# RWKV-7 layer: group norm in three spans of tokens, own outputs of four chunks as one product

### What does this kernel compute?

```python
def step(state, inp):
    r_t, w_t, k_t, v_t, a_t, b_t = inp
    sa = jnp.einsum('bhvk,bhk->bhv', state, a_t)
    state = (state * w_t[:, :, None, :] + sa[..., None] * b_t[:, :, None, :]
             + v_t[..., None] * k_t[:, :, None, :])
    return state, jnp.einsum('bhvk,bhk->bhv', state, r_t)
wkv_t, ys = lax.scan(step, wkv0.astype(f32), seq)
y = jnp.moveaxis(ys, 0, 1)
mu = jnp.mean(y, axis=-1, keepdims=True)
var = jnp.mean(jnp.square(y - mu), axis=-1, keepdims=True)
yn = ((y - mu) * lax.rsqrt(var + LNX_EPS)).reshape(B, T, D) * lnx_g + lnx_b
bonus = (jnp.sum(r * k * r_k, axis=-1, keepdims=True) * v).reshape(B, T, D)
out = ((yn + bonus) * g) @ w_o
```

### Which lines change?

Own outputs: the solved keys of a quad's four chunks are copied by ScalarE onto the diagonal blocks of a 128x128 matrix for each head (`k_diag`, zeroed once by GpSimd, filled for tokens 0 to 127 and refilled for 128 to 255), and one product over all 128 partitions replaces four of 32. Group norm: three spans of 128, 64 and 96 tokens; the means of a span are taken as soon as its chunks are through the chain; the last steps (bonus, low part) are made for channel tiles 0 to 3 of all spans first. The split of the first half of `w_o` on VectorE moves to a place before the last two `advance`. The two state transposes write to PSUM banks 4 to 7.

```diff
+        SPANS = (slice(0, P), slice(P, P + 2 * CH), slice(P + 2 * CH, T))
...
 def adds(ng, q):
-                    for g in range(4):
-                        for half in range(2):
-                            s = slot(ng, half, 4 * q + i)
-                            mm = nc.tensor.matmul(PS[half_of(half), 4 + g, 4 * N + i * CH:4 * N + (i + 1) * CH],
-                                                  v_tok[group(g), s, :], k_tok[group(g), s, N:KW],
-                                                  start=True, stop=True)
+                if q == 0:
+                    pe.wait_ge(diag_s.sem, diag_s.at(ng + 2))
+                for i in range(4):
+                    for half in range(2):
+                        s = slot(ng, half, 4 * q + i)
+                        mm = nc.tensor.matmul(PS[half_of(half), 4 + i, 4 * N:4 * N + GT], v_tok[:, s, :],
+                                              k_diag[:, s - HEADS16 * ng, :], start=True, stop=True)
...
 TensorE, the chain
             for j in range(3, 8):
                 step(j)
                 outputs(j)
-                if j == 4:
+                if j == 3:
                     pe.wait_ge(y_out.sem, y_out.at(2))
                     pe.wait_ge(scaled.sem, scaled.at(1))
-                    for c in range(C):
-                        mm = nc.tensor.matmul(PS[:, c // 4, c % 4 * P:(c % 4 + 1) * P], head_mean[:, :], y[:, c, 0:P],
-                                              start=True, stop=True)
-                    mm.then_inc(mean_s.sem, 1)
+                    means(0, 0, 4)
+                if j == 5:
+                    deviations(0, 6)
                 if j == 6:
-                    deviations(0, 6)
+                    pe.wait_ge(y_out.sem, y_out.at(4))
+                    pe.wait_ge(centred.sem, centred.at(1))
+                    means(1, 1, 8)
+            pe.wait_ge(stepped.sem, stepped.at(16))
+            spread_deviations(0, 4, 0)
             pe.wait_ge(y_out.sem, y_out.at(5))
...
+            means(2, 0, 4)
+            deviations(1, 2)
+            deviations(2, 3)
+            pe.wait_ge(mixed_s.sem, mixed_s.at(1))
             state_rows_out(0)
-            pe.wait_ge(root_s.sem, root_s.at(2))
-            spread_deviations(slice(P, T)).then_inc(spread_s.sem, 1)
-            pe.wait_ge(out_made.sem, out_made.at(1))
+            pe.wait_ge(centred.sem, centred.at(3))
+            pe.wait_ge(root_s.sem, root_s.at(3))
+            spread_deviations(1, 0, 0)
+            spread_deviations(2, 0, P)
             state_rows_out(1)
...
 GpSimd
+            pool.wait_ge(double_pe.sem, double_pe.at(4))
+            nc.gpsimd.memset(k_diag[:, :, :], 0.0).then_inc(diag_s.sem, 1)
...
 ScalarE, the quads
+            def diagonal_keys(ng):
+                act.wait_ge(k_solved.sem, k_solved.at(2 * ng + 2))
+                act.wait_ge(diag_s.sem, diag_s.at(ng + 1))
+                for g in range(4):
+                    ins = nc.scalar.activation(k_diag[group(g), :, group(g)],
+                                               k_tok[group(g), HEADS16 * ng:HEADS16 * (ng + 1), N:KW], ACT.Copy)
+                ins.then_inc(diag_s.sem, 1)
+
+            diagonal_keys(0)
             for i, (ng, q) in enumerate(quads()):
...
+                if i == 1:
+                    diagonal_keys(1)
...
 ScalarE, the norm
+            make_hi(act, w_out + 1, early=True)
+            square(0)
+            root(0)
+            square(1)
+            square(2)
+            root(1)
             state_copy(0)
+            root(2)
+            mixed_hi(0, 0)
+            mixed_hi(1, 0)
             state_copy(1)
+            for part, q in ((2, 0), (0, 1), (1, 1), (2, 1)):
+                mixed_hi(part, q)
...
 VectorE, the norm
             advance(4)
+            centre(0, slice(0, 2), 4)
             advance(5)
             finish(3, 4)
+            make_lo(dve, w_out, early=True)
             advance(6)
+            inverse_deviation(0, 6)
             advance(7)
+            centre(1, slice(1, 2), 8)
             finish(4, 6)
-            inverse_deviation(0, 6, early)
-            make_lo(dve, w_out, early=True)
...
+            gated(0)
+            centre(2, slice(0, 2), 4)
+            spread_over(0, 4, 0, 0, 2).then_inc(mixed_s.sem, 1)
+            inverse_deviation(1, 2)
+            inverse_deviation(2, 3)
+            dve.wait_ge(mixed_s.sem, mixed_s.at(1))
+            add_bonus(0, 0)
+            gated(1)
+            step(spread_over(1, 0, 0, 0, 2))
+            add_bonus(1, 0)
+            gated(2)
+            mixed_lo(0, 0)
+            step(spread_over(2, 0, P, 0, 1))
+            add_bonus(2, 0)
+            mixed_lo(1, 0)
+            step(spread_over(2, 0, P, 1, 2))
+            mixed_lo(2, 0).then_inc(in_lo.sem, 1)
+            for part in range(3):
+                add_bonus(part, 1)
+            for part in range(3):
+                ins = mixed_lo(part, 1)
+            ins.then_inc(in_lo.sem, 1)
             make_lo(dve, w_out + 1, early=True)
```

More of the change, by code:

```diff
@@ L240, in build @@
         "power_pe", "power_out", "double_pe", "double_out", "deviation", "shifted", "scaled",
-        "key_squares", "key_sums", "key_inverse", "key_root", "key_spread", "key_scaled", "modulated", "key_mixed",
+        "key_squares", "key_sums", "key_inverse", "k_diag", "key_spread", "key_scaled", "modulated", "key_mixed",
         "summed_decay", "earlier_decay", "decays", "chunk_decay", "receptance", "bonus_parts", "bonus_sums", "bonus_made",
@@ L1792, in stage_rwkv @@
          receptance, bonus_parts, bonus_sums, bonus_made, gate_pe, based_keys, load3) = (S[n] for n in (
-             "key_squares", "key_sums", "key_inverse", "key_root", "key_spread", "key_scaled", "modulated", "summed_decay",
+             "key_squares", "key_sums", "key_inverse", "root_ready", "key_spread", "key_scaled", "modulated", "summed_decay",
              "earlier_decay", "decays", "chunk_decay", "receptance", "bonus_parts", "bonus_sums", "bonus_made", "gate_pe",
@@ L1818, in stage_rwkv @@
         carry = at("carry", hi_at + 28672, [P, 8, C, KW])
+        k_diag = at("k_diag", unit(12), [P, HEADS16, P])
         carry_s = at("carry_sample", hi_at + 55296 + 8704, [P, C, KW])
@@ L2278, in stage_rwkv @@
             "y_own_out", "step_pe", "stepped", "y_pe", "y_out", "rows_pe", "rows_out", "out_pe", "out_made"))
-        tok_pe, tok_out = S["tok_pe"], S["tok_out"]
+        tok_pe, tok_out, diag_s = S["tok_pe"], S["tok_out"], S["k_diag"]
         x_copied, power_pe, power_out, double_pe, double_out = (S[n] for n in (
@@ L2285, in stage_rwkv, with by_tile @@
             "deviation", "shifted", "scaled"))
-        LATE = T - P
+        SPANS = (slice(0, P), slice(P, P + 2 * CH), slice(P + 2 * CH, T))
+        def by_tile(banks, t, per_bank):
+            w = t.stop - t.start
+            return PS[:, banks, 0:per_bank * w].rearrange("p b (i t) -> p b i t", t=w)
         w_out = first_chunk["rwkv_w_o"]
@@ L2434, in state_rows_out, with means @@
                 for c in range(C):
-                    mm = nc.tensor.transpose(PS[0:N, 2 + c // 4, c % 4 * P:(c % 4 + 1) * P],
+                    mm = nc.tensor.transpose(PS[0:N, 4 + 2 * g + c // 4, c % 4 * P:(c % 4 + 1) * P],
                                              states[(8, "s1")[g]][:, c, :], ident)
                 mm.then_inc(out_pe.sem, 1)
+            def means(part, bank, per_bank):
+                t = SPANS[part]
+                w = t.stop - t.start
+                for c in range(C):
+                    at0 = c % per_bank * w
+                    mm = nc.tensor.matmul(PS[:, bank + c // per_bank, at0:at0 + w], head_mean[:, :], y[:, c, t],
+                                          start=True, stop=True)
+                mm.then_inc(mean_s.sem, 1)
             def deviations(part, bank):
                 pe.wait_ge(squared_s.sem, squared_s.at(part + 1))
-                t = (slice(0, P), slice(P, T))[part]
+                t = SPANS[part]
                 for c in range(C):
@@ L2445, in deviations, with spread_deviations @@
                 mm.then_inc(deviation_s.sem, 1)
-            def spread_deviations(t):
+            def spread_deviations(part, bank, at0):
+                pe.wait_ge(root_s.sem, root_s.at(part + 1))
+                t = SPANS[part]
                 w = t.stop - t.start
@@ L2450, in spread_deviations @@
                     for g in range(4):
-                        mm = nc.tensor.matmul(PS[:, 4 + g, k * w:(k + 1) * w], from_head[group(g), k, :],
+                        mm = nc.tensor.matmul(PS[:, bank + g, at0 + k * w:at0 + (k + 1) * w], from_head[group(g), k, :],
                                               var[group(g), t], start=True, stop=True)
-                return mm
+                mm.then_inc(spread_s.sem, 1)
             pe.wait_ge(masked_a.sem, masked_a.at(1))
@@ L2531, in recurrence_pe @@
                 outputs(j)
-                if j == 4:
+                if j == 3:
```

(93 more changed lines are left out.)

### Where does the old version spend its time?

One profiled execution on the slowest core, in us unless ns is written; L12 is line 12 of the kernel. 1 busy time (PEld: TensorE's weight loads), 2 busy tenths in 40 slices (PEclk: granted clock), 3 DMA queues, 4 the chain that ended last, 5 costly groups with the idle time before them and its releaser, 6 DMA issues. The chain is left out here.

```text
span 1338.1 us, 25170 instructions
## 1 busy us (share of the span) xinstructions
PE 1244.9 (93%) x11246; PEld 1203.2 (90%) x11246; DVE 798.5 (60%) x829; ACT 521.4 (39%) x587; POOL 44.7 (3%) x44
## 2 busy tenths in 40 slices
PE   5999999999799999987998888799999999999998
PEld 4999999978799999977886777699999999999997
DVE  3657633679766673349879753666663356665332
ACT  4433323533643332342671623253333244333322
POOL 0100000200010000000000200010000001000000
PEclk9999999999899999997998987799999999999998
DMA  6254445442145444553341000244445533544420
GB/s 222 99 182 164 158 163 175 144 142 75 63 148 162 162 157 161 177 160 108 114 142 36 3 10 4 79 158 158 157 166 176 195 114 118 170 158 175 170 95 36
DMA packets 99242, 175.83 MB, mean 131 GB/s; under 512 B 11616, under 2 KB 18808, under 8 KB 99150
## 3 DMA queue, kind: packets, MB, share of 16 engines
q1 hardware_dynamic: 98828, 174.35, 39.4%
q10 hardware_dynamic: 322, 0.10, 0.0%
HBM read 172.11 MB, written 2.33 MB: 130 GB/s over the span
## 5 line engine op out<-in xcount | busy, mean ns | idle before, releaser
L330 DVE TENSOR_TENSOR w_lo<-raw,w_hi 128x2048 fp32r<-128x2048 f32 (+1 forms) x104 | 237.2, 2281 | 282.6 <-ACT w_hi L316 282.3
L316 ACT ACTIVATE w_hi<-raw 128x2048 fp32r<-128x2048 f32 (+1 forms) x104 | 197.5, 1900 | 313.3 <-PE PS L347 312.2
L345 PE MATMUL PS<-mlp_x_hi,w_hi 128*128 128x288 f32 x1024 | 305.1, 298 | 4.9 <-PEq L1061 3.4
L345 PE MATMUL PS<-ff_hi,w_hi 128*128 128x288 f32 x1024 | 303.2, 296 | 0.0
L346 PE MATMUL PS<-ff_hi,w_lo 128*128 128x288 f32 x1024 | 302.3, 295 | 0.0
L346 PE MATMUL PS<-mlp_x_hi,w_lo 128*128 128x288 f32 x1024 | 302.2, 295 | 0.0
L347 PE MATMUL PS<-mlp_x_lo,w_hi 128*128 128x288 f32 x1024 | 301.3, 294 | 0.0
L347 PE MATMUL PS<-ff_lo,w_hi 128*128 128x288 f32 x1024 | 301.2, 294 | 0.0
L345 PEld LDWEIGHTS PS<-mlp_x_hi,w_hi 128*128 128x128 f32 x1024 | 192.0, 187 | 7.2 <-issue 3.8
L347 PEld LDWEIGHTS PS<-ff_lo,w_hi 128*128 128x128 f32 x1024 | 192.9, 188 | 0.0
L347 PEld LDWEIGHTS PS<-mlp_x_lo,w_hi 128*128 128x128 f32 x1024 | 192.9, 188 | 0.0
(11 more groups left out here) (458 smaller groups left out, 1400.8 us busy)
## 6 DMA issues: line engine op xcount, KB each, us to landing
raw<-in_w_up SPq DMA_DIRECT2D x64, 1024.0 KB, 5.3
raw<-in_w_down SPq DMA_DIRECT2D x64, 1024.0 KB, 5.0
raw<-in_attn_w_in SPq DMA_DIRECT2D x6, 1024.0 KB, 6.0
raw<-in_attn_w_out SPq DMA_DIRECT2D x4, 1024.0 KB, 4.9
raw<-in_rwkv_w_r SPq DMA_DIRECT2D x4, 1024.0 KB, 4.8
raw<-in_rwkv_w_k SPq DMA_DIRECT2D x4, 1024.0 KB, 4.9
raw<-in_rwkv_w_v SPq DMA_DIRECT2D x4, 1024.0 KB, 4.9
raw<-in_rwkv_w_o SPq DMA_DIRECT2D x4, 1024.0 KB, 5.0
```

Of the source, the lines that this page charges most:

```text
L316: nc.scalar.activation(w_hi[:, n % SPLITS, :, 0:width], raw[:, n % RAWS, :, 0:width], ACT.Copy) \
L330: nc.vector.tensor_tensor(w_lo[:, n % SPLITS, :, 0:width], raw[:, n % RAWS, :, 0:width], w_hi[:, n % SPLITS, :, 0:width].bitcast(F32), ALU ...
L345: nc.tensor.matmul(out, hi, rhs_hi(k), start=first and k == 0, stop=False)
```

### How fast was the old version?

| what | value |
| --- | --- |
| time, median of 3 runs | 1343.69 us (1343.65 to 1344.23) |
| profiled execution, its own time | 1339.83 us |
| span of the profile | 1338.1 us |
| TensorE busy | 1244.9 us (93%) |
| VectorE busy | 798.5 us (60%) |
| ScalarE busy | 521.4 us (39%) |
| granted TensorE clock, mean | 0.966 |

### What happened to the run time?

Run time went down by 0.58%.

The changed kernel took 1334.21 us (median of 5 runs, 1331.71 to 1338.41) against 1343.65 us for the kernel before (5 runs, 1341.97 to 1344.23): ratio 0.9942, 95% interval 0.9925 to 0.9959. The profiled execution took 1331.71 us with a span of 1329.9 us, 8.2 us shorter than before.

A forecast was written before the change was run, and what follows sets the result against it. TensorE's supply was taken to bound the quads and VectorE's serial chain the group norm; 3 us less from each stretch, together about 5.7 us, gave 1343.7 to 1338 us, range 1334.5 to 1342.

The forecast's parts named there:

- The quads: First carry product to state transposes, 22.6 us: 2.4 us saved, perhaps 1.5 from gaps, about 1 given back; sum 3 less.
- a small product at 59 ns: Quads: 32 own-output products a quad at 59 ns, 1.9 us, become 1.3 us of wider ones, saving 0.6 a quad.
- The term for closed gaps: Quads: fewer instructions should close perhaps 1.5 us more of the gaps in which TensorE is starved.
- The eight block-diagonal products of a quad: Quads: eight wider products replace 32 own-output products in each quad, estimated at 1.3 us.
- the wait for ScalarE to refill the diagonal: Third quad: waiting for ScalarE's refill gives back about 1 us.
- The chain: Stretch in front of the norm: ends perhaps 0.7 us later, since the split and an extra set of means stand in it.
- The norm: Last output sum to first ready x_lo half, on VectorE: 17.6 us becomes 13.5 us.
- The count of VectorE's work: Norm: about 11.5 us of VectorE work after the last sum, at 1.22 us per 1,024 elements.
- the waits: Norm: 2 us of waits for variances and spreads, which need TensorE and ScalarE in turn.
- The weight split: The 2.23 us split leaves the norm for the slack of the chain in front.
- The way to slower, 1347 us,: Split delays state chain 2.2 us, wide products at half clock add 2.8, spans wait for each other; 0.07 slower.

### Why was the prediction right, and which of its steps were not?

The direction was right, and the point of 1338 us gave 5.7 us of a gain that was 9.4 us by the medians and 7.8 us by the ratio of 0.9942 (5.5 to 10.1). The time of 1334.21 us lies 0.3 us under the lower end of the range, 1334.5 us; set on the 1343.69 us from which the forecast started, the ratio gives 1335.9 us, inside it. The terms of the forecast (quads 2.4 + 1.5 - 1, norm 4.1, chain -0.7) add up to 6.3 us, and the 5.7 is not their sum.

The main cause of the gain is the number of instructions in the quads. With the block-diagonal own outputs alone the kernel was faster by 0.42% (interval 0.16 to 0.68%), with the new norm alone by 0.08% (interval from 0.04% slower to 0.19% faster), with both by 0.58% (0.41 to 0.75%); and with 24 single-column products added to each quad of the changed kernel, so that it had as many instructions as before, the gain was gone (0.09%, interval from 0.10% slower to 0.27% faster). What the new norm adds to the short quads is not resolved by the times, as 0.42 and 0.58% have overlapping intervals.

- **The quads, forecast 2.9 us less, measured 4.4.** The prediction priced a small product at 59 ns by its place in the stream, gaps included, counted 2.4 us of work saved at that price and 1.5 us of closed gaps beside it; it did not see that both are one thing. TensorE's busy time in the quads stayed the same (13.28 and 13.34 us), so that what was saved was idle time. Between the ends of the gaps on issue there were 255 or 256 instructions every 3.74 to 4.02 us, with one packet of the instruction queue 2.3 to 2.4 us ahead of each end. Taking out a quarter of 1,536 instructions takes out one and a half such blocks, at their mean of 3.87 us an estimate of 5.8 us; with that part of the change alone the quads measured 5.3 us less. The term for closed gaps (1.5 us) was the one too small: waits on issue fell from 6.5 to 1.0 us. The eight block-diagonal products of a quad (1.3 us forecast, 1.09 measured at full clock) and the wait for ScalarE to refill the diagonal (1 us, 1.25) were near the forecast.
- **The chain, forecast 0.7 us longer, measured 1.2 us shorter.** This step had the wrong sign. The prediction looked for the clock only as a risk of the block-diagonal products and left out what it already cost. Before, TensorE stood still for 2.12 us in the second quad, the granted clock fell to 0.50 in that gap, at 797.0 us, and it stayed there until 817.4 us, 5.3 us into the chain. Of the two levels, 2.4 and 1.2 GHz, that is the lower. The Trainium skill, page "TensorE: Matmul & The Clock Gate", names these two levels in its Part 1. The trace agrees: outside the moments of change the windows read 1.00 or 0.50, and eight block-diagonal products took 1.09 us at the one and 1.98 us at the other. After, the chain ran at 1.00 throughout and took 24.80 us. Its first four sets of products took 3.91 us for that, where they had taken 6.00, and a wait of 1.14 us for ScalarE's squares went away, as VectorE now centres the first span ahead of an output sum and not behind it; together that paid for the new set of means of 2.00 us. The kernel with the padded quads ran the same chain at a mean clock of 0.83 in 28.97 us.
- **The norm, forecast 17.6 to 13.5 us, measured 13.40.** The count of VectorE's work (11.5 us, measured 10.97) and of the waits (2, measured 2.2) was right, but it held at a clock that stayed up for the first 12 of the 13.4 us, which the prediction did not ask for. In the kernel with the new norm alone and in the one with padded quads the same norm took 14.68 and 14.80 us, and there the clock fell 5 us into it. That is not shown to come from the quads: in both the clock had been back at 1.00 for over 20 us, and TensorE's waits in the norm up to there were the same.
- **The weight split, moved from the norm into the chain.** That it hides in the chain held: the chain took 24.80 us with it and without. That the three spans themselves gain is not shown: with the split put back behind the last sum the norm took 16.66 us, 0.92 less than before, while their extra means put 2.00 us into the chain, of which the vanished wait gives 1.14 back.
- **The way to slower, 1347 us,** needed a split that delays the chain by 2.2 us, block-diagonal products at half clock in every quad and spans that wait for each other. Half clock came only in the third quad, and the split delayed nothing.

One thing lies outside every step: in the profiles quads, chain and norm lost 9.8 us, and 1.9 us came back ahead of them, where no step of the forecast looks. That the total came nearer to the forecast than the stretches did is luck.

By one profile of each kernel the two parts are worth more together than apart: summed over quads, chain and norm there are 6.2 us less for own outputs alone, 0.3 us less for the norm alone, and 9.8 us less for both. The times do not resolve this. The difference goes with the clock: the chain and norm of the new kind took 38.2 us behind short quads and 43.8 us behind long ones, and 4.2 to 4.3 us of that lie in the chain, where the half clock comes over from the quads.

What stays open: how far ahead TensorE's instructions are fetched, and why a block takes 3.74 to 4.02 us here, was not tried. Nor do these traces settle when the clock falls. With the own outputs alone and with the late split TensorE waited alike in the third quad (0.67 and 1.53 us, 0.68 and 1.53 us); the clock fell there in the second kernel and not in the first.

### What carries over to other kernels?

Where many tiny products stand in a row, count instructions before work: when the windows between gaps on issue all hold the same number of instructions, it is that number which has to fall, and one wide product with zeros in it can beat four exact ones. Then follow the gaps into the stretches behind them, since a clock lost there can be paid for later, by products that nobody changed (here 4.2 us in the chain). And be careful with pricing the parts of a change one by one where one part may decide the clock at which the other runs.

### What did the runs show of the hardware that was not expected?

- Instructions come to TensorE in blocks of 256, one 16.4 KB packet each, and TensorE resumed 2.3 to 2.4 us after the packet. At 3.74 to 4.02 us a block this is about 15 ns an instruction, while the first products of the quads, with no gap on issue among them, ran at 6 ns (some 385 records in the 2.35 us from 789.55 to 791.9 us).
- A set of eight means (two product instructions each, 128x128 weights) took 2.05 us for 128 columns, 2.02 for 96 and 2.00 for 64: fewer columns gained next to nothing, so a further span costs a whole further set.
- A lowered clock outlasts its gap: it stayed at 0.50 for 20.4 us in the kernel before and for 27.3 us in those with the new norm alone and with padded quads, and for under 4 us where the quads were short.
